# First pieces of x and of the weights as contiguous runs in DRAM, and eleven instead of five warm-up matmuls, in a decoder layer on eight cores

**Trace summary.** How to read it: one execution, slowest core, us unless ns; L and a number is a source line. 1 busy time by engine, 2 the same in 40 slices (tenths; PEclk the granted TensorE clock), 3 DMA queues, 4 the chain that set the end, 5 groups by cost and what they waited for, 6 DMA issues and landing times.

```text
span 373.8 us, 3385 instructions; the slowest of 8 cores (367.8 to 373.8 us)
## 1 busy us (share of the span) xinstructions
PE 307.9 (82%) x1107; PEld 173.3 (46%) x1107; DVE 229.0 (61%) x546; ACT 112.7 (30%) x216; POOL 132.8 (36%) x97
## 2 busy tenths in 40 slices
PE   4999999999999998796884976899886697666462
PEld 3788788777888784753221422223421121111110
DVE  0555999508216177499978249954177955555465
ACT  2554864354162945314100050004110003000001
POOL 1000649154081909061252324434343425434000
PEclk9689989999999999999898999889999869999997
DMA  6996540570396079989999999999999999999971
GB/s 120 334 310 192 206 190 3 182 269 0 121 310 244 0 252 322 336 223 307 345 340 338 349 332 349 336 338 342 323 348 344 332 343 342 338 340 339 320 273 28
DMA packets 15121, 99.60 MB, mean 266 GB/s; under 512 B 1852, under 2 KB 2108, under 8 KB 4736
## 3 DMA queue, kind: packets, MB, share of 16 engines
q0 software_dynamic: 9360, 67.11, 52.9%
q1 hardware_dynamic: 5744, 32.27, 27.4%
HBM read 99.12 MB, written 0.26 MB: 266 GB/s over the span
## 4 chain that ended last, share of the span: by engine, by line
PE 51%; DVE 19%; DMA 19%; issue 6%; ACT 3%; POOL 0%; SPq 0%; DVEq 0%; POOLq 0%
PE proj L353 23%; DMA tile<-in_experts,eidx 17%; PE small L642 11%; DVE xd L1166 4%; PE small L407 3%; PE proj L616 3%; DMA raw<-in_w_in 2%; DVE adiag L1174 1%; DVE h L1056 1%; PE proj L622 1%; PE small L510 1%; PE small L441 1%; PE small L602 1%; PE small L591 1%; ACT gel L864 1%
## 5 line engine op out<-in xcount | busy, mean ns | idle before, releaser
L642 PE MATMUL small<-tile,adiag 128*64 128x512 f32 x256 | 127.2, 644 | 46.8 <-DVE adiag L1174 46.6
L1233 POOL DMA_INDIRECT tile<-in_experts,eidx x63 | 69.5, 1103 | 122.7 <-PE small L642 109.3
L1166 DVE CUSTOM_DVE_ANT_0 xd<-tile,h 128x1024 f32<-128x1024 f32 x64 | 78.4, 1224 | 36.8 <-DMA tile<-in_experts,eidx 35.5
L642 PEld LDWEIGHTS small<-tile,adiag 128*64 128x64 f32 x256 | 34.4, 146 | 137.8 <-DVE adiag L1174 81.5
L1210 POOL TENSOR_TENSOR lo<-raw,hi 128x1024 fp32r<-128x1024 f32 x16 | 40.6, 2566 | 47.9 <-ACT hi L681 47.9
L864 ACT ACTIVATE gel<-dots 128x1 f32<-128x1 f32 x64 | 12.8, 204 | 135.5 <-DVE dots L1166 135.4
L1174 DVE TENSOR_SCALAR adiag<-cst,gel,gate 128x64 f32<-128x64 f32 x64 | 22.5, 352 | 29.1 <-ACT gel L864 28.9
L353 PE MATMUL proj<-x_hi,hi 128*128 128x512 f32 x64 | 27.1, 423 | 4.8 <-DVE lo L895 4.8
L353 PE MATMUL proj<-x_lo,hi 128*128 128x512 f32 x64 | 26.8, 419 | 0.0
L353 PE MATMUL proj<-x_hi,lo 128*128 128x512 f32 x64 | 26.7, 417 | 0.0
L353 PE MATMUL proj<-hi,x_hi 128*128 128x512 f32 x64 | 26.6, 416 | 0.0
(11 more groups left out here) (228 smaller groups left out, 410.3 us busy)
## 6 DMA issues: line engine op xcount, KB each, us to landing
raw<-in_w_in SPq DMA_DIRECT2D x10, 1024.0 KB, 9.0
wo_m<-in_w_out SPq DMA_DIRECT2D x1, 2048.0 KB, 14.9
wo_a<-in_w_out SPq DMA_DIRECT2D x1, 2048.0 KB, 13.9
wq_first<-in_w_query SPq DMA_DIRECT2D x2, 1024.0 KB, 7.6
wq_b<-in_w_query SPq DMA_DIRECT2D x1, 2048.0 KB, 15.0
wq_c<-in_w_query SPq DMA_DIRECT2D x1, 2048.0 KB, 20.9
wq_d<-in_w_query SPq DMA_DIRECT2D x1, 2048.0 KB, 26.8
x_raw<-in_xT SPq DMA_DIRECT2D x3, 512.0 KB, 11.5
```

The costliest lines, as they stand in the source:

```text
L642: ins = mm(acc_banks[i][0:T, :], adiag[n % DIAGS][:], tile[n % SLOTS][:, 1, i * 512:(i + 1) * 512], start=False, stop=n == TILES - 1)
L1166: v.tensor_tensor_reduce(out=xd[:], in0=tile[n % SLOTS][:, 0, :], in1=h1[:], scale=1.0, scalar=0.0, op0=ALU.mult, op1=ALU.add, accum_out=d ...
L1233: nc.gpsimd.indirect_dma_start(tile[n % SLOTS][:].rearrange("p a d -> p (a d)"), None, experts, bass.IndirectOffsetOnAxis(eidx[:, n // TOP ...
```

**Starting point.**

| what | value |
|---|---|
| measured time, median of 3 runs | 375.8 us (375.22 to 375.82) |
| the profiled execution's own time | 375.63 us |
| span of the profiled core (core 7, the slowest) | 373.8 us |
| spans of the eight cores | 367.8 to 373.8 us |
| TensorE busy | 307.9 us (82%) |
| VectorE busy | 229.0 us (61%) |
| moved by DMA | 99.60 MB, mean 266 GB/s |

**Computes.**

```
def _token_mixing(h, w_in, conv_w, conv_b, w_mq, w_mk, b_igate, b_fgate, mh_norm_g, w_out):
    proj = h @ w_in                                  # h: 512 x 1024, w_in: 1024 x 3080
    q_a, k_a, v_a, x_m, v_m, o_m, gates = jnp.split(proj, SPLIT_POINTS, axis=-1)
    attn = _dilated_attention(q_a, k_a, v_a)         # 8 heads x 64
    mlstm = _mlstm_mixer(x_m, v_m, o_m, gates, conv_w, conv_b, w_mq, w_mk, b_igate, b_fgate, mh_norm_g)
    return jnp.concatenate([attn, mlstm], axis=-1) @ w_out
...
h = _layer_norm(DEEPNORM_ALPHA * h + _token_mixing(...), ln1_g, ln1_b)
h = _layer_norm(DEEPNORM_ALPHA * h + _peer(h, w_query, sub_keys, w_down, w_up), ln2_g, ln2_b)
```

**Change tried.**

`xT` and the weights of `XM` are laid out on the host so that every chunk is one contiguous run in DRAM, in the order partition, block, column. The weights of `XM` become an input of their own, `w_xm`; `in_w_in` keeps its copy of them, which is no longer read. The chunks, their order, their sizes, the queue and the tiles in SBUF stay as they are. `WARM_UP` goes from 5 to 11; the warm-up matmul itself is not changed.

```
-WARM_UP = 5
+WARM_UP = 11
...
+            def chunk(flat, k0, k1):
+
+                return flat[k0 * P * S:k1 * P * S].rearrange("(p k s) -> p k s", p=P, k=k1 - k0)
+
             for i, (k0, k1) in enumerate(CHUNKS):
-                sp.dma_start(x_raw[:, k0:k1, :], xT[:, k0:k1, :]).then_inc(x_in[i], 16)
+                sp.dma_start(x_raw[:, k0:k1, :], chunk(xT, k0, k1)).then_inc(x_in[i], 16)
                 piece, j = k0 // HALF_K, k0 % HALF_K
-                sp.dma_start(raw[piece][:, j:j + k1 - k0, :], w_in[XM, :, k0:k1, :]).then_inc(xm_w_in[i], 16)
+                sp.dma_start(raw[piece][:, j:j + k1 - k0, :], chunk(w_xm, k0, k1)).then_inc(xm_w_in[i], 16)
...
+    def chunked(w):
+
+        return np.concatenate([blocked(w)[:, k0:k1].ravel() for k0, k1 in CHUNKS])
+
...
+        "w_xm": chunked(w_in[:, SEGMENT_COLUMNS[XM] * W:(SEGMENT_COLUMNS[XM] + 1) * W]),
...
-        maps.append({**shared, "in_xT": np.ascontiguousarray(blocked(window.T)),
+        maps.append({**shared, "in_xT": chunked(window.T),
```

More of the change, by code:

```diff
@@ L73, with build @@
              ("backlog", 40, 47), ("gates", 4), ("tiles", 47, TILES))
-WARM_UP = 5
+WARM_UP = 11
 EARLY = 8
-def build(nc, xT, x_own, w_in, w_gate, gate_bias, conv, w_mq, w_mkT, mh_g, w_out, ln1, ln2, w_query, sub_keys,
+def build(nc, xT, w_xm, x_own, w_in, w_gate, gate_bias, conv, w_mq, w_mkT, mh_g, w_out, ln1, ln2, w_query, sub_keys,
           experts, consts, masks, rows, out):
@@ L1308 @@
     nc = bacc.Bacc("TRN2", target_bir_lowering=False, num_devices=1)
-    names = ("xT", "x_own", "w_in", "w_gate", "gate_bias", "conv", "w_mq", "w_mkT", "mh_g", "w_out", "ln1", "ln2",
+    names = ("xT", "w_xm", "x_own", "w_in", "w_gate", "gate_bias", "conv", "w_mq", "w_mkT", "mh_g", "w_out", "ln1", "ln2",
              "w_query", "sub_keys", "experts", "consts", "masks", "rows")
```

**After the run.** The edit saved 0.55% of the run time.

The changed kernel took 374.45 us in the median of 9 runs (372.32 to 388.74), against 375.79 us (374.61 to 376.17) of the kernel before in the same rounds. The ratio of the two is 0.9945, 95% interval 0.9919 to 0.9972: 2.1 us faster. The profiled execution took 373.79 us; its slowest core, core 7 again, has a span of 372.0 us.

What follows compares the result with a forecast made beforehand. TensorE was taken to bound the first 36 us, after the first weight piece arrives; 1.7 us earlier start plus 2.4 us full clock, 4.1 us, less 0.6 us: 375.8 - 3.5 = 372.3 us, range 370.4 to 374.8 us.

Steps and rivals of the forecast that it cites:

- stage: The kernel's first 36 us, the projections, where the saving of 4.1 us was expected, most of it reaching the end.
- both terms: At the first projections on TensorE: 1.7 us from starting earlier and about 2.4 us from running at full clock.
- a start at 5.5 to 7.5 us: First projection: with 512 KB in by 4 to 6 us and then split, the data would let TensorE start then.
- 1.7 us of earlier start: First projection: it starts when the warm-ups end near 8.5 us instead of at 10.2 us.
- 2.4 us of full clock: First projections: with no pause after the warm-ups, 11 matmuls take 0.22 us each instead of 0.43 us.
- TensorE is the bound from its first projection on: From the first projection at 10.22 us, TensorE was said to hold the chain for 25.68 us.
- GpSimd's split of the third segment: Starts at 40.22 us, 2.5 us a piece, only just ahead of TensorE; could lose some gain, within 0.6 us taken off.
- The fear of a lower clock in denser work: A lower granted clock once work is denser could lose some of the gain, within the 0.6 us taken off.
- The way to a slower kernel: At the start: transfers no faster, warm-ups slow until 10.3 us, then a clock fall; 376.7 us, chance of slower 0.06.

**Why the prediction was partly right.**

It said 372.3 us, faster by 3.5 us; measured were 2.1 us, and 2.9 us in a second set of runs. Direction and stage were right, and so were both terms for the core they were read from. The size was too large, because that core was taken for the kernel, and the sum left out the arrival of the third chunk.

**The main cause** of the gain is the new layout, which lets the early pieces of x and of the first weights arrive sooner. With the layout and five warm-ups the kernel ran at 0.9926 of before (0.9894 to 0.9959); with eleven warm-ups and the old layout at 0.9999 (0.9975 to 1.0024). The rates show it: 133 and 153 GB/s over 2.5 to 5 us and 5 to 7.5 us, on the mean of the cores, became 224 and 244 GB/s, and the first weights began to be split at 4.7 instead of 7.4 us. The forecast that they would allow a start at 5.5 to 7.5 us was right: with the new layout and five warm-ups TensorE started at 5.6 to 6.3 us.

**The step that failed: core 7 was taken for the kernel.** The prediction added 1.7 us of earlier start and 2.4 us of full clock, both read from core 7, to 4.1 us. For core 7 that was good: it started 1.5 us earlier (10.22 to 8.70 us), its slow matmuls (0.43 us from one to the next instead of 0.23 us) cost 2.1 us less, and the first segment ended 3.8 us earlier (35.74 to 31.90 us). But core 7 was the core with the latest first weights. On the mean of the eight cores the start moved by 0.7 us (8.9 to 8.2 us), the slow matmuls cost 1.7 us less (1.9 to 0.3 us), and the segment ended 2.5 us earlier (33.3 to 30.8 us). The time is that of the slowest core, and which core that is changes from run to run (six different ones in nine runs), so a lead of one core is not the kernel's: over the runs of the second set the mean span fell by 2.2 us and the slowest core by 2.6 us.

**The 2.4 us of full clock were there, but it is not the extra warm-ups that the kernel needed for them.** The prediction took 11 matmuls at 0.43 us instead of 0.22 us after a pause of 4.8 us, at a granted clock of 0.50, the lower level of 1.2 GHz. On every core of that execution the first projections were slow, 6 to 13 matmuls, also on cores 0 and 1, whose windows show a granted clock of 1.00; they cost 1.5 to 2.7 us a core. The Trainium skill, TensorE: Matmul & The Clock Gate, Part 1, says that the number of matmuls at the low clock varies from run to run of the same kernel; the trace agrees in that it varies, here from core to core. With the new layout most of the pause is gone without more warm-ups: five end at 5.5 to 5.9 us, the first projection follows at 5.6 to 6.3 us, and 2.0 matmuls are slow on the mean instead of 8.4. With the old layout the extra warm-ups took the slow matmuls away too (8.4 to 1.4 on the mean), but the waits for the chunks grew from 0.2 to 0.9 us, and the slowest core gained 0.2 us.

**What the sum left out is the third chunk.** x and the first weights come in five chunks of 1, 1, 2, 2 and 2 blocks, so the third has two of the eight blocks and four more behind it. The prediction held that TensorE is the bound from its first projection on, so that an earlier start is worth its full size. That was so on core 7 and on four more cores of the first profile of the changed kernel. In a second profile of it seven of the eight cores waited 0.6 to 2.5 us, and the segment ended at 31.3 us, although TensorE started at 7.8 us. With the new layout and five warm-ups it started 2.3 us earlier than with eleven and ended the segment at the same time (30.6 against 30.8 us). The third chunk was ready at 13.8 to 14.7 us with the new layout and at 15.7 us before, and 72 matmuls (16.6 us) follow it. The six extra warm-ups mostly fill time that would have been waiting.

**The loss behind the stage was put in the wrong place, and is not shown to be a cost of the change.** GpSimd's split of the third segment, feared as the next wait, started at 35.2 us instead of 40.2 us and stayed ahead. Core 7 led by 4.03 us at the output projection and lost 1.4 us at the first query projection: 22 matmuls took 4.25 us and not 2.88 us, at a granted clock of 0.64 and 0.80 where before had 1.00. Four of the other cores lost the like in the kernel before. On the mean of the cores the lead at the output projection, 131.7 - 129.1 = 2.6 us, was still 2.7 us at the end of the profile. The fear of a lower clock in denser work is not borne out in the first segment: the stretch at 0.81 was on the same two cores before and after the change, and cost about 1.4 us there before and 1.2 us after. The way to a slower kernel (warm-ups slow to 10.3 us, layout without effect) did not come, as the warm-ups made way for the first projection at 8.7 us on core 7; the prediction gives no sum for its 376.7 us.

**Why the old layout was slow** is shown in part: the pitch of 16 KB between the rows of a piece is one cause. Rows padded to 18 KB, no more contiguous than before, gave 0.9933 (0.9908 to 0.9958), the same as contiguous pieces. The same inputs without the padding gave 0.9978 (0.9944 to 1.0012): the split of the first weights went from 4.5 back to 6.1 us, and the mean span was 1.5 us below before instead of 2.4 us. These two ran on different chips, but on the chip of the second the same inputs at a pitch of 32 KB had the first weights at 4.9 us. The rest, from 6.1 to 7.1 us, goes with the first weights lying in the large weight input instead of one of their own; that pair, too, ran on different chips, and chance is not excluded. The Trainium skill, DMA: Bandwidth & Descriptors, Latency and other measured facts, has lower rates for row pitches at large powers of two, from 512 KiB up, and names both a few KiB of padding and contiguous tiles as remedies. The trace agrees in that both remedies work here, at the far smaller pitch of 16 KB. But a pitch of 32 KB gave 0.9954 (0.9930 to 0.9979), with the first weights nearly as early as with 18 KB (4.5 us) and the third chunk ready at 14.7 us, as in the second profile of the contiguous pieces. So which places of the DRAM the rows meet in, and why 16 KB is worse than 32 KB for the first pieces, stays open. Eight cores fetch at once in all these runs; one core alone was not tried.

**What to carry to other kernels.**

Before sizing a gain from one core of eight, read the same stage on all of them: here the slowest core of the profile was also the one with the latest first weights. Read the clock from the pace of the matmuls too, and not only from the granted clock of a window. In a pipelined start look for the chunk from which the engine never waits again; the stage cannot end before its arrival plus the work behind it, and an earlier first matmul is worth nothing beyond that. Busy DMA engines at a low rate can point to the address pattern: try a row pitch padded by a few KB, as 2 KB did here.

**What the runs showed of the hardware.**

- The DMA engines of core 7, 80 to 89% busy over 2.5 to 7.5 us, moved 87 to 97 GB/s with rows at a 16 KB pitch, the weights inside the large input, and 229 to 243 GB/s at an 18 KB pitch in inputs of their own. The means of the eight cores over 2.5 to 5 and 5 to 7.5 us: 133 and 153 GB/s before, 202 and 185 with 16 KB in an input of its own, 245 and 222 with 18 KB, 280 and 208 with 32 KB, 224 and 244 with contiguous pieces.
- Of power-of-two pitches the larger was not the worse: first weights ready to split at 4.9 us with 32 KB, 6.1 us with 16 KB in an input of its own and 7.1 to 7.4 us with 16 KB inside the large weight input.
- After the same pause for the layer norm, the same 22 matmuls took 2.88 us in one execution and 4.25 us in another on one core, at a granted clock of 1.00 and of 0.64 to 0.80.
- A granted clock of 1.00 in a window does not prove full pace: core 0 of the kernel before ran nine matmuls at 0.43 us each instead of 0.23 us from 9.6 to 13.6 us, with 1.00 in both of its windows.
- At a granted clock of 0.81 the matmuls of 512 columns came every 0.26 us instead of 0.23 us (cores 6 and 7, before and after).
